# GpSimd centres three chunks in each of two more norms; the slot comparisons, the idle products and the order of the last sums change

## The diff under test

GpSimd centres chunks 3, 5 and 7 of norms 1 and 2, each time behind its `low` of the first unit after the memory's units (`U_FF[0]`, `U_ATT[1]`); ScalarE copies the mean for it into `acc_q` in those norms too, and VectorE waits for those chunks in place of centring them. The eight comparisons that make `p_slot` become three, of 4, 3 and 1 tiles. One idle product of three goes from behind the routing's products. The last sums run in the order shares 0, shares 1, placed 0, placed 1, shares 3, shares 2, placed 3, placed 2; before, shares and placed alternated for the tiles 0, 1, 3, 2.

```diff
--- before.py
+++ after.py
@@ -45,7 +45,7 @@
 PAIRS = STATIC + SPILL
 ROUTE = 2 * P + 2 * EXPERTS + 23 + 16 + PAIRS + 1 + 2 * PAIRS + 1
 TOPK = 128
-KEEP_WARM = 3
+KEEP_WARM = 2
 ZW = 7 * P
 ZC = 3 * P
 DIFF_SLOPES = [2.0 ** -(h + 1) for h in range(DIFF_H)]
@@ -392,7 +392,7 @@
         pool_cent, CENTRED_AFTER = first_lo, 3
         dve_square, SQUARED_AFTER = d_half, DIFF_H * TT
         NORM_AT = [(n + 1, 3 * n + 3) for n in range(6)] + [(6, 20), (8, 22)]
-        BY_POOL = {4: (2, 3, 4, 5, 6, 7), 5: (4, 5, 6, 7)}
+        BY_POOL = {1: (3, 5, 7), 2: (3, 5, 7), 4: (2, 3, 4, 5, 6, 7), 5: (4, 5, 6, 7)}
         SQUARED_BY_VECTOR = (3, 5, 7)
         FOLDED, UNFOLDED = (0, 1, 2, 3, 4), (5, 6, 7)
         MEAN, SQUARE, VAR, RSTD = 4, 5, 6, 7
@@ -504,8 +504,9 @@
         WEIGHTS_BEFORE = (32, 16, 48, 16 * 9, 64, 16, 48)
         LINES_BEFORE, ROWS_BEFORE, HIGH_BEFORE = 64, 16, 1
         FINISHED = (0, 1, 3, 2)
-        SUMMED = (6, 8, 10)
-        SLOTS_PLACED = 2 * TT + 4
+        SUMMED = (7, 8, 11)
+        SLOT_PARTS = ((0, 4), (4, 7), (7, 8))
+        SLOTS_PLACED = len(SLOT_PARTS) + 4
         CLEARED = 16 * (2 * TT + 5)
 
         def kin(p):
@@ -897,11 +898,19 @@
             pool.tensor_tensor(wl[:, 1, 4:8, :], raw[:, 1, 4:8, :], wh[:, 1, 4:8, :].bitcast(F32), ALU.subtract
                                ).then_inc(lo_done, 2)
             def centre(n):
-                pool.wait_ge(mean_kept, KEPT_AFTER + n - 3)
+                pool.wait_ge(mean_kept, KEPT_AFTER + 1 + sum(m < n for m in BY_POOL))
                 for c in BY_POOL[n]:
                     pool.tensor_tensor(X[:, c], X[:, c], acc_q[:], ALU.subtract).then_inc(pool_cent, 1)
 
-            lows(2, U_FF[1])
+            lows(2, U_FF[0])
+            low(Lin(U_FF[0]))
+            centre(1)
+            low(Lin(U_FF[0] + 1))
+            lows(U_FF[0] + 2, U_ATT[1])
+            low(Lin(U_ATT[1]))
+            centre(2)
+            low(Lin(U_ATT[1] + 1))
+            lows(U_ATT[1] + 2, U_FF[1])
             low(Lin(U_FF[1]))
             centre(4)
             low(Lin(U_FF[1] + 1))
@@ -935,7 +944,7 @@
             pool.memset(e_rows[:], 0.0).then_inc(cleared, 1)
             pool.wait_ge(cleared, 2)
             pool.wait_ge(x_sent, LINES_BEFORE + 16 * TT)
-            pool.wait_ge(placed, 2 * TT + 2)
+            pool.wait_ge(placed, len(SLOT_PARTS) + 2)
 
             def gather(p):
                 if p >= 4:
@@ -963,7 +972,7 @@
 
             for p in range(3):
                 gather(p)
-            pool.wait_ge(placed, 2 * TT + 4)
+            pool.wait_ge(placed, len(SLOT_PARTS) + 4)
             pool.wait_ge(chunk_done, 2 * U_RT + 1)
             spilled_weights(spills[0])
             gather(3)
@@ -1696,7 +1705,7 @@
             def turned_rows(p):
                 act.wait_ge(e_xtr, p + 1)
                 if p == 1:
-                    act.wait_ge(placed, 2 * TT + 4)
+                    act.wait_ge(placed, len(SLOT_PARTS) + 4)
                 if p >= 2:
                     act.wait_ge(e_hmm, p - 1)
                 act.activation(e_xt[p % 2][:, 0:4], ps[:, 2].rearrange("p (c n) -> p c n", c=4), ACT.Copy).then_inc(e_xa, 1)
@@ -2012,7 +2021,7 @@
                     own(ln_dve, 2 * n + 1)
                     dve.tensor_scalar(acc_s[:, 0], ps[:, VAR], 0.0, LN_EPS, ALU.max, ALU.add).then_inc(ln_dve, 1)
                     if apart:
-                        dve.wait_ge(mean_kept, KEPT_AFTER + n - 3)
+                        dve.wait_ge(mean_kept, KEPT_AFTER + 1 + sum(m < n for m in BY_POOL))
                     for c in range(2):
                         centre(c)
                 dve.wait_ge(ln_act, on_act)
@@ -2024,7 +2033,7 @@
                             if c >= 2:
                                 centre(c)
                             if c not in apart:
-                                own(cent, KC * n + c + 1 - sum(len(BY_POOL.get(m, ())) for m in range(n)))
+                                own(cent, KC * n + c + 1 - sum(len(BY_POOL.get(m, ())) for m in range(n)) - sum(e < c for e in apart))
                         if n in FOLDED or n == 6 and c < 2:
                             if n in FOLDED and c >= 2:
                                 dve.wait_ge(xh_ready, KC * event + c - 1)
@@ -2483,8 +2492,10 @@
 
             listed(0, gathered)
             own(p_step, 13)
-            for n in range(2 * TT):
-                dve.tensor_scalar(p_slot[:, n], places, slot[:, n:n + 1], None, ALU.is_equal).then_inc(placed, 1)
+            for first, last in SLOT_PARTS:
+                dve.tensor_tensor(p_slot[:, first:last], places.unsqueeze(1).to_broadcast([P, last - first, P]),
+                                  slot[:, first:last].unsqueeze(2).to_broadcast([P, last - first, P]), ALU.is_equal
+                                  ).then_inc(placed, 1)
 
             def listed_rows(n, dst, none):
 
@@ -2553,7 +2564,7 @@
 
             def with_placed(t):
                 b = PLACE_BANKS[t]
-                own(y_sum, (5, 7, 11, 9)[t])
+                own(y_sum, (5, 6, 10, 9)[t])
                 if t == FINISHED[-1]:
                     for part in range(2):
                         cols = slice(part * T, (part + 1) * T)
@@ -2580,9 +2591,14 @@
                     for n in range(LAST):
                         for t in range(TT):
                             row_places(n, t)
-            for t in FINISHED:
-                with_shares(t)
-                with_placed(t)
+            with_shares(0)
+            with_shares(1)
+            with_placed(0)
+            with_placed(1)
+            with_shares(3)
+            with_shares(2)
+            with_placed(3)
+            with_placed(2)
 
 
 
@@ -3409,12 +3425,13 @@
             for t in range(TT):
                 x_flip(t)
             for n in range(2 * TT):
-                pe.wait_ge(placed, n + 2)
+                if n in [first for first, _ in SLOT_PARTS]:
+                    pe.wait_ge(placed, 2 + [first for first, _ in SLOT_PARTS].index(n))
                 mm = pe.matmul(ps[:, 0, 2 * P:2 * P + PAIRS], p_slot[:, n], p_listed[:, n, 0],
                                start=n == 0, stop=n == 2 * TT - 1)
             mm.then_inc(p_mm, 1)
             pe.wait_ge(p_step, 18)
-            pe.wait_ge(placed, 2 * TT + 2)
+            pe.wait_ge(placed, len(SLOT_PARTS) + 2)
             for n in range(2 * TT):
                 mm = pe.matmul(ps[:, 0, 2 * P + PAIRS:2 * P + 4 * PAIRS], p_slot[:, n],
                                p_listed[:, n, 1:4].rearrange("p k n -> p (k n)"),
```

## What the kernel has to compute

```python
def layer_norm(x, g, b):
    mu = jnp.mean(xf, -1, keepdims=True)
    var = jnp.mean(jnp.square(xf - mu), -1, keepdims=True)
    return (xf - mu) * lax.rsqrt(var + LN_EPS) * g + b

x = layer_norm(ALPHA * x + memory_cross_attention(...), ln_g[i, 1], ln_b[i, 1])   # norms 1 and 4
x = layer_norm(ALPHA * x + conv_glu(...), ln_g[i, 2], ln_b[i, 2])                 # norms 2 and 5

# experts: the best group, the best two experts in it; y = sum of their shares
y = y + combine[:, e:e + 1] * (hid @ w_down[e])      # for each expert e
x = x + y
```

## Baseline

| | |
|---|---|
| median of 3 runs | 2510.89 us (2510.75 to 2511.26) |
| the profiled execution | 2509.14 us, span 2507.3 us, granted clock 0.998 |
| TensorE busy | 2480.6 us, 99% |
| VectorE, ScalarE, GpSimd busy | 43%, 40%, 41% |
| GpSimd's `low`, both lines | 447.0 + 477.2 us, 378 instructions |

### One profiled run, no edit

One profiled execution on the slowest core, in us unless ns is written; L12 is line 12 of the kernel. 1 busy time (PEld: TensorE's weight loads), 2 busy tenths in 40 slices (PEclk: granted clock), 3 DMA queues, 4 the chain that ended last, 5 costly groups with the idle time before them and its releaser, 6 DMA issues. The chain is left out here.

```text
span 2507.3 us, 35625 instructions
## 1 busy us (share of the span) xinstructions
PE 2480.6 (99%) x13956; PEld 1970.5 (79%) x13956; DVE 1067.3 (43%) x2122; ACT 994.9 (40%) x1625; POOL 1033.8 (41%) x495
## 2 busy tenths in 40 slices
PE   9999999999999999999999999999999999999998
PEld 7777887788888888888887877888886887788655
DVE  5666625543224322322236355433244854534324
ACT  4566443432323333333344434323235346534222
POOL 3231543544445433333332435444453334544342
PEclk9999999999999999999999999999999999999999
DMA  5211332333232542324232313332322422226788
GB/s 174 68 55 64 118 101 84 101 109 98 89 99 94 186 115 68 102 68 107 66 99 101 112 57 84 100 99 89 98 84 60 135 93 96 68 83 218 269 318 308
DMA packets 301637, 284.42 MB, mean 113 GB/s; under 512 B 19630, under 2 KB 277055, under 8 KB 300980
## 3 DMA queue, kind: packets, MB, share of 16 engines
q1 hardware_dynamic: 292116, 272.58, 34.4%
q0 software_dynamic: 9360, 9.78, 1.4%
q10 hardware_dynamic: 16, 0.03, 0.0%
HBM read 302.96 MB, written 24.67 MB: 131 GB/s over the span
## 5 line engine op out<-in xcount | busy, mean ns | idle before, releaser
L869 POOL TENSOR_TENSOR wl<-raw,wh 128x1024 fp32r<-128x1024 f32 (+1 forms) x189 | 447.0, 2365 | 1294.5 <-ACT wh L997 1220.8
L2613 PE MATMUL ps<-xh,wh 128*128 128x512 f32 x1672 | 664.3, 397 | 4.6 <-DVE xl L1762 2.0
L2615 PE MATMUL ps<-xl,wh 128*128 128x512 f32 x1672 | 652.2, 390 | 0.0
L2614 PE MATMUL ps<-xh,wl 128*128 128x512 f32 x1672 | 651.2, 389 | 0.0
L872 POOL TENSOR_TENSOR wl<-raw,wh 128x1024 fp32r<-128x1024 f32 (+1 forms) x189 | 477.2, 2525 | 3.0 <-ACT wh L1006 3.0
L997 ACT ACTIVATE wh<-raw 128x1024 fp32r<-128x1024 f32 (+1 forms) x184 | 191.3, 1039 | 561.5 <-PE ps L2615 555.3
L2613 PEld LDWEIGHTS ps<-xh,wh 128*128 128x128 f32 x1672 | 314.1, 188 | 85.0 <-issue 14.5
L2615 PEld LDWEIGHTS ps<-xl,wh 128*128 128x128 f32 x1672 | 313.8, 188 | 66.8
L2614 PEld LDWEIGHTS ps<-xh,wl 128*128 128x128 f32 x1672 | 314.3, 188 | 61.7 <-issue 0.2
L2613 PE MATMUL ps<-ah,wh 128*128 128x512 f32 x608 | 241.5, 397 | 2.5 <-DVE X L1946 1.1
L2615 PE MATMUL ps<-al,wh 128*128 128x512 f32 x608 | 236.9, 390 | 0.0
(11 more groups left out here) (435 smaller groups left out, 3403.7 us busy)
## 6 DMA issues: line engine op xcount, KB each, us to landing
raw<-in_ffn_w_in SPq DMA_DIRECT2D x88, 512.0 KB, 4.9
e_w<-in_w_experts SPq DMA_DIRECT2D x29, 1536.0 KB, 11.7
raw<-in_dil_w_qkv SPq DMA_DIRECT2D x72, 512.0 KB, 4.7
raw<-in_w_in SPq DMA_DIRECT2D x42, 512.0 KB, 4.7
raw<-in_xatt_w_kv SPq DMA_DIRECT2D x32, 512.0 KB, 4.4
raw<-in_ffn_w_out SPq DMA_DIRECT2D x32, 512.0 KB, 4.1
raw<-in_diff_w_qkv SPq DMA_DIRECT2D x22, 512.0 KB, 4.5
raw<-in_xatt_w_q SPq DMA_DIRECT2D x16, 512.0 KB, 4.5
```

Source lines behind the costliest of these rows:

```text
L869: pool.tensor_tensor(wl[:, s, 0:4, 0:n], raw[:, s, 0:4, 0:n], wh[:, s, 0:4, 0:n].bitcast(F32), ALU.subtract).then_inc(lo_done, 1)
L2613: pe.matmul(dst, stat_h, mov_h, start=first, stop=False)
L2614: pe.matmul(dst, stat_l, mov_h, start=False, stop=False)
L2615: return pe.matmul(dst, stat_h, mov_l, start=False, stop=last)
```

## On the chip

The edit hardly moved the run time (+0.16%).

| | before | changed |
|---|---|---|
| median of 20 runs each | 2510.40 us (2508.03 to 2511.55) | 2514.06 us (2511.96 to 2516.55) |
| ratio | | 1.0016, 95% interval 1.001 to 1.0022 |
| the profiled execution, its span | 2509.14 us, 2507.3 us | 2514.6 us, 2512.7 us |
| granted clock over the span | 0.998 | 0.998 |
| TensorE's waits for `xl` in norms 1 and 2 | 0.8 + 0.4 us | 2.6 + 1.6 us |

The change costs 3.66 us by the medians. The time lies in the predicted range, on the slower side that was forecast.

The account below looks back on a forecast made before the run. The prediction took TensorE, busy 99% of the span, to bound the kernel. Its terms +3.7 (norms), -1.2 (end) and -0.5 us (slots and idle products) gave +2.0 us, so 2513.0 us, range 2510.0 to 2515.6.

Parts of the forecast that it names:

- the slower side that was forecast: Whole kernel: +2.0 us, to 2513.0 us; chance 0.87 of within 0.2%, 0.10 of slower by over 0.2%.
- The norms' price: Norms 1 and 2: VectorE stands for chunk 3 but spares three centrings; about +1.9 and +1.8 us, together +3.7 us.
- That VectorE wouldn't make it up: Norms 1 and 2, strongest way to a clear loss: each norm costs its full 3.9 us, time about 2517 us.
- The comparisons and the idle product: Routing: three wide comparisons about 0.2 us shorter, one idle product less before the first gathered rows; together -0.5 us.
- the end: Last sums: the second addition of shares moves into VectorE's 1.71 us wait ahead of the first placed sum; -1.2 us.
- the output's DMA: Writing of the output at the end: may give a little of the -1.2 us back; no size given.
- the sum of +2.0 us: Whole kernel: norms +3.7, end -1.2, slots and idle products -0.5 us.
- a term of the sum: Last sums at the kernel's end: the term forecast as -1.2 us.

## Looking back

### Why the time came out on the slower side, and which step failed

**The main cause, foreseen and shown.** GpSimd was given the centring of chunks 3, 5 and 7 of norms 1 and 2, behind its split of the first weight unit after the norm. That split can't start before TensorE has finished the first of the memory's units, which frees the place of the next one (GpSimd stood 2.90 us for it, until 446.00), so GpSimd began to centre at 450.71 us, while VectorE needed chunk 3 at 448.2. VectorE, whose program has that chunk next, stood 3.8 us in each norm; TensorE, which takes the chunks as they come, stood idle for them 4.2 us instead of 1.2 us, and from the same instruction to the same instruction the two norms took 3.96 us longer. With the centring of the two norms given back to VectorE the kernel took 2509.70 us, 0.9997 of the kernel before. With the same centring moved ahead of the split it took 2509.11 us, and those waits of TensorE were 0.

**The norms' price was right.** The prediction took VectorE's wait (3.9 us) less the three centrings that it no longer does (2.0 us), and got 1.9 and 1.8 us; measured were 2.19 and 1.77 us. It came about as described: in norm 1 VectorE's `xl` of chunk 3 starts 3.06 us later than before (452.87 to 455.93), that of chunk 5 2.56 us later (456.95 to 459.51) and those of chunks 6 and 7 2.06 us later (458.99 to 461.05), so VectorE gains at each centring that it is spared, and TensorE's wait is largest where chunk 3 is needed (1.58 us). That VectorE wouldn't make it up, which would have cost 3.9 us in each norm, did not happen.

**The comparisons and the idle product were right.** For three wide comparisons in place of eight, and one idle product of TensorE less, -0.5 us was forecast and -0.47 us measured: 1.36 us of comparisons in place of 1.65, and TensorE turns the first gathered rows as they land (it waits 0.41 us for them) where before idle products ended after them.

**The step that failed is the end.** The prediction moved the second addition of shares, 1.22 us, into the 1.71 us in which VectorE stood ahead of the first placed sum, booked -1.2 us, and left open that the output's DMA gives a little of it back. Both halves of this step came out otherwise.

It took for granted that the data of that addition were there. They weren't: the tile is read back by an accumulating DMA (it adds what it reads to the tile) that starts after the last scatter, and in its new place the addition waited 1.51 us for it, which pushed the first placed sum 0.95 us back; the last addition of shares waited another 0.29 us. So VectorE stood 1.80 us in place of 1.71, and its last sum came 0.17 us sooner behind the last product of the experts, not 1.2. In the old place that addition comes after the data, so the trace of before shows no wait for them. The last tile's read lands 16.47 us after its issue; in the new order a whole sum and two halves stand behind it, in the old one the two halves alone.

And the output's DMA gave back more than VectorE won: from the end of the last sum to the end of the span it took 3.17 us in place of 2.58, 0.59 us more. The last two writes landed 2.8 us after their issue, before 2.1 us. In the new order the whole tile ahead of them is issued only 0.6 us before the first of them, in the old one 1.9 us before. All three traces with the new order show the later landing (2.8, 2.8 and 3.3 us), both with the old one 2.1 us. That the whole tile's write is what delays them is argued from these times; no run tested it alone.

The chain that ended last in the changed kernel, in order of time:

```profile
2482.01 4.99 DMA shares<-e_y,p_scatter
...
2489.42 16.47 DMA x_tok<-shares
...
2507.12 1.22 DVE x_tok L2576
...
2508.93 0.60 DVE x_tok L2572
```

It no longer runs through TensorE at the end but through the scatter and the read back. The end cost 0.42 us where 1.2 us were to be won, and with the old order put back it took 17.8 us again for 18.25. So the sum of +2.0 us came out as 3.9 by the parts and 3.66 by the medians. That the time still lies in the predicted range is owed to the range's width (2510.0 to 2515.6 us), since a term of the sum had the wrong sign. A slip of 0.1 us changes nothing: 2510.89 + 2.0 is 2512.9, not 2513.0.

**Two explanations that fall.** The Trainium skill, in Perfetto Trace Analysis, section Optimizing Scalar/DVE Operations, warns that GpSimd and VectorE share a read port of SBUF, the memory that the tiles lie in, so that moving work between the two might not help. That would have been another way to lose the time; the run with the centring ahead of the split speaks against it here: while GpSimd centred from 442.58 to 446.39 us, VectorE's centring of chunk 2 at 445.10 took 0.68 us, as without GpSimd beside it. This holds for the instructions seen there, which read one input from `ps`. The other explanation is that GpSimd's centring is too slow wherever it stands: it takes 1.26 us where VectorE's takes 0.68 us, 1.85 times as long, but ahead of the split the same centrings made no wait. The Trainium skill's GPSIMD Engine Reference, section 3.1, gives 1.96 as the ratio of GpSimd's time to VectorE's for an addition of two float32 tensors; the 1.85 here, for a subtraction of 512 columns, agrees roughly. Neither decides the outcome: the place in the program does.

### What to carry to other kernels

Work handed to an idle engine is as early as its place in that engine's program, not as the engine's busy share: look up when the instruction ahead of it ends, and when the taker needs the first piece (450.9 against 448.3 us here). An instruction moved forward into a wait needs its data at the new place; no wait in the old trace says only that they were there at the old one, so look up when the DMA lands. And of several last additions, the one that waits for the latest data should have the least work behind it, and the write of a whole tile just ahead of the last writes is to be counted in (they landed after 2.8 us here, not 2.1); both are read from the traces of the end and were not tested by themselves.

### What the runs showed of the hardware

TensorE's clock fell in the profiled execution of the changed kernel, in a place that the change doesn't touch, with the engine busy through the stretch ahead of it (first row). The stretches of one core: duration, busy time and instructions of TensorE, its weight loads, VectorE, ScalarE and GpSimd, the granted clock, the DMA's share and GB/s:

```profile
1947.00:1953.20 6.20, 6.20 (x41) 4.40 (x40) 2.70 (x6) 4.30 (x8) 3.85 (x2) 1.00 0.34 117
...
1955.00:1958.20 3.20, 3.20 (x16) 3.20 (x17) 1.70 (x4) 0.42 (x1) 0.00 (x0) 0.51 0.95 295
```

and the kernel before over the same instructions:

```profile
1949.00:1954.00 5.00, 5.00 (x34) 3.59 (x32) 3.45 (x7) 1.88 (x4) 1.15 (x1) 1.00 0.53 166
```

In the stretch from 1955.0 matmuls of 256 columns follow each other at 0.21 us, afterwards at 0.12 us: the lower of the two levels, 1.2 GHz, and then 2.4 GHz. The lag behind the kernel before grows there from 3.94 to 5.41 us, by 1.47 us. The execution with the norms given back and the one with the centring ahead of the split show it too (granted clock 0.91 over 1945 to 1965 us), the one with the old end did not (1.00). So it comes and goes from one execution to the next, and what brings it on is open. One execution of each kernel can't show whether the change makes it more frequent; but the two other kernels whose traces show it have the median of the kernel before. It is as large as 0.4 of the 3.66 us that were looked for, and two single traces would have charged it to the change.

The accumulating read of four tiles of 512 KB from DRAM lands 13.9 us after its issue in the median, up to 16.47 us, where the plain reads of as much data issued beside it take 6.8 us in the median, both in flight together.
